# A Mamba-2 mixer stage with its convolution in super-tiles of 512 tokens instead of 256

## Chip, cores and metric

One Trainium2 chip, all 8 cores, one launch. The metric is device time of the slowest core in microseconds (us); the median over several executions is quoted.

## What is computed

One layer of a hybrid decoder. Each core takes one prompt sequence of 2048 tokens and 16 of the 128 sample sequences (4 new tokens each), 2112 token rows in all. The change touches only the Mamba-2 branch, cut here to what matters:

```python
xbc = silu(causal_conv(xbc, conv_w) + bias)          # 4 taps, 1536 channels
x   = (xh * dt[..., None])                           # 16 heads of 64
a_cs = cumsum(dt * a)                                # per chunk of 128 tokens
wmat = einsum(C, B)[:, None] * exp(segsum(a_cs))     # 128 x 128 per head
y_diag = einsum(wmat, x)
st  = einsum(B, exp(a_cs[-1] - a_cs), x)             # new state of the chunk
h   = h * exp(a_cs[-1]) + st                         # recurrence over 16 chunks
y_off = einsum(C, h_in, exp(a_cs))
y = (y_diag + y_off + xh * d_skip) * silu(z)
y = y * rsqrt(mean(y*y per group) + eps) * ssm_norm
```

## The kernel before

It is written by hand: five engine programs side by side, tied by semaphores, each with its instructions in a fixed order. Three phases follow each other: phase A (norm, projections, attention), **phase B (the mixer, the only one that changes)** and phase CDE (gates, output projection, MLP).

Phase B walks over 17 chunks: `ci` 0 to 15 are 128 prompt tokens each, `ci` 16 is the 64 sample rows. Inside the walk lies a second stream, the convolution, cut in units `(S, j)`. Before, a unit is 2 blocks of 128 channels times 256 tokens: 8 super-tiles `S` times 6 pairs `j`, 48 units. A unit runs through all engines:

- `conv_proj` (L1180, TensorE): the projection into PSUM bank "P".
- `raw` (L1413, ScalarE): copy to the SBUF buffer `rawb`.
- `halo` (L1731 and L1734, GpSimd): the three carried tokens go in at the head of `rawb`, its last three are kept.
- `conv_mm` (L1191, TensorE): four taps as matmuls with diagonal weights, into bank "Q".
- `tanh` (L1423, ScalarE).
- `conv_out` (L1565 and L1571, VectorE): into `xbcs`, double buffered by super-tile.

Nine units run ahead of the walk, mixed with its setup; then three per chunk (called p0, p1, p2 here) for chunks 0 to 12, and none for 13 to 16.

A chunk itself has these steps. VectorE: `outputs` (L1616, L1620), `add_state` (L1635), `gate` (L1628), then for the next chunk `dt_x` (L1583), `weights` in two halves (L1593) and `decay_x` (L1602), and `scaled` (L1643). ScalarE: `keep_cb`, four `exps` (L1433), `squares` (L1453), the copy of the state to bf16 (L1547), `keep_h0T`, `keep_m` (L1471). GpSimd: `decay_state` (L1758), `rstd` (L1741, L1745), and the fetch of a sample state (L1750). TensorE: `turn_m` of the chunk before (L1291, needs `scaled`), `ydiag` (L1230, L1234), `yoff` (L1248), `sample_out`, `states`, `turn_x` of the next chunk, `segs` (L1202, L1203) and `turn_h0` (L1267). `raw_rows` (L1281) comes in three of the last chunks. The order of TensorE in one chunk is: p0 `conv_proj`, `turn_m`, `ydiag`, `yoff`, `sample_out`, `states`, p1 `conv_proj`, `turn_x`, `segs` 0 and 1, p0 `conv_mm`, `segs` 2 and 3, p2 `conv_proj`, p1 `conv_mm`, `turn_h0`, p2 `conv_mm`. Seven PSUM banks are handed out in a ring in that order, so a step also waits for whoever has to empty the bank that was filled seven places earlier.

The decay exponents of a chunk reach `segs` as rows of a tile `md`: 16 transfers per chunk on SyncE's queue (L1145), into the one tile that there is, so they start when the `segs` of the chunk before are done.

Of the kernel before, what the change touches and what calls it, by code (L numbers as in the profile page):

```python
# [103 lines left out]
def build_program():  # L104
# [34 lines left out]
    with st:  # L139
# [42 lines left out]
        rawtm = arena[:, O_SPARE + 768:O_SPARE + 2304]  # L182
        O_UPD = O_SPARE + 2304
        gzd = nc.dram_tensor("gzd", [NT, D], BF16, kind="Internal").ap()

# [666 lines left out]
        def phase_B():  # L852
            A = Bump(arena, abf, [(O_UPD, O_SPARE + 4736), (O_G + 6144, O_G + 8448), (O_FREE, ARENA_WORDS)])
            o_xbcs = A.take(3072)
            xbcs = [A.bview(o_xbcs + i * 1536, 12 * 256).rearrange("p (b t) -> p b t", b=12) for i in range(2)]
            o_h0 = A.take(1024)
            h0b = [A.bview(o_h0 + i * 512, 1024).rearrange("p (a c) -> p a c", a=8) for i in range(2)]
            scv = rawtm
            o_ygz = A.take(2048)
            yb = A.fview(o_ygz, 1024)  # L860
            gz = [A.bview(o_ygz + 1024 + i * 512, 1024) for i in range(2)]
            dA3 = A.fview(o_ygz, 17 * 96).rearrange("p (t j h) -> p t j h", t=17, j=3)
            o_L = A.take(1024)
            Lb = A.bview(o_L, 2048)
            raws = A.bview(o_L, 12 * 112).rearrange("p (b c) -> p b c", b=12)
            wT = A.bf(2048)
            md = A.bf(2048)
            acs = A.bf(NT)
            Eall = A.f32(3 * 272).rearrange("p (j c) -> p j c", j=3)
            hst = A.f32(1024)  # L870
            hst_bf = A.bf(1024)
            o_xdt = A.take(1024)
            xdt = A.bview(o_xdt, 1024)
            xdd = A.bview(o_xdt + 512, 1024)
            dAx = A.fview(o_xdt, 1024)
            m_tm = A.bf(1024)
            h0T = A.bf(1024)
            r1 = [m_tm.bitcast(F32), h0T.bitcast(F32)]
            snw = A.f32(1024)
            rawb = [A.bf(528)[:, 0:518].rearrange("p (b t) -> p b t", b=2) for _ in range(2)]  # L880
            B_tm = A.bf(256).rearrange("p (g n) -> p g n", g=2)
            cbm = A.bf(256)
            xbss = A.bf(12 * 64).rearrange("p (b c) -> p b c", b=12)
            carry = A.bf(40)[:, 0:36].rearrange("p (b i) -> p b i", b=12)
            st8 = A.f32(16)
            yfm = A.f32(512)
            hout = A.fview(o_h0, 1024).rearrange("p (a c) -> p a c", a=8)
            NEGI = cb[0:96, B_NEGI:B_NEGI + 16]
            NEGS = cb[0:64, B_NEGS:B_NEGS + 64]
# [4 lines left out]
            PR = [(S, j) for S in range(8) for j in range(6)]  # L894
            pn = {x: n for n, x in enumerate(PR)}

            def seg_n(ci):
                return 4 if ci < 16 else 2
# [11 lines left out]
            def take(*x):  # L910
                unit[x] = len(unit)

            for n in range(9):
# [24 lines left out]
            take("Q", *PR[8])  # L938
            for ci in CH:
# [13 lines left out]
                if 13 <= ci < 16:  # L953
                    take("rs", ci - 13)
# [27 lines left out]
            md_in = landed("md_in", [(ci, h) for ci in CH for h in range(16)])  # L982
# [115 lines left out]
            class Chunk:  # L1098


                def __init__(self, ci):
# [16 lines left out]
                def X(self, blk):  # L1118
                    if self.sample:
                        return xbss[:, blk, :]  # L1120
                    l0 = (self.ci % 2) * 128
                    return xbcs[self.S % 2][:, blk, l0:l0 + 128]
# [6 lines left out]
            with nc.Block() as block:  # L1129
                @block.sync  # L1130
                def _(e):
# [21 lines left out]
                    sp.wait_ge(zeroed, "md")  # L1153
                    load_md(0)
                    sp.wait_ge(ac_lo, 4)
# [3 lines left out]
                    for ci in PC:  # L1159
                        if ci + 2 < 17:  # L1160
                            load_md(ci + 2)
                            load_gz(ci + 2)
                    sp.wait_ge(hout_set, 1)
                    e.dma_start(out=nsp.rearrange("(blk q) n -> q blk n", q=128), in_=hout).then_inc(*nsp_out.up("nsp"))
                    sp.wait_ge(raw_kept, 2)
                    for l in range(1, 4):
                        e.dma_start(out=ncs[:, l - 1, :], in_=rawtm[3 + l * 16:3 + (l + 1) * 16, :]).then_inc(*raw_out.up("s", l))
                    e.dma_start(out=ncp, in_=rawtm[0:3, :]).then_inc(*raw_out.up("p"))
# [3 lines left out]
                def _(e):  # L1172
                    pe = Eng(seen["pe"], e)

                    def conv_proj(S, j):
                        wait_bank(pe, "P", S, j)
                        for b in range(2):
                            blk = 2 * j + b
                            for kc in range(8):
                                i = e.matmul(bank("P", S, j)[:, b * 256:(b + 1) * 256], lhsT=wx[:, kc, blk * 128:(blk + 1) * 128],  # L1180
                                             rhs=hT[:, kc, S * 256:(S + 1) * 256], start=(kc == 0), stop=(kc == 7))
                        i.then_inc(*cproj.up(S, j))

                    def conv_mm(S, j):
# [4 lines left out]
                        for b in range(2):  # L1189
                            for i_ in range(4):  # L1190
                                i = e.matmul(bank("Q", S, j)[:, b * 256:(b + 1) * 256], lhsT=diagW[:, 2 * j + b, i_, :], rhs=rawb[sl][:, b, i_:i_ + 256],  # L1191
                                             start=(i_ == 0), stop=(i_ == 3))
                        i.then_inc(*cmm.up(S, j))

                    def segs(ci, qs):
                        c = Chunk(ci)
                        pe.wait_ge(md_in, ci, 15)
                        for q in qs:
                            hs = slice(q * c.hq, (q + 1) * c.hq)
                            out = bank("sg", ci, q)[c.rs, 0:512].rearrange("p (h l) -> p h l", h=c.hq)  # L1200
                            wait_bank(pe, "sg", ci, q)
                            e.matmul(out, lhsT=c.acs, rhs=c.md[:, hs, :], start=True, stop=False)  # L1202
                            e.matmul(out, lhsT=idb[c.rs, c.rs], rhs=c.NEG.unsqueeze(1).to_broadcast([c.R, c.hq, c.R]),  # L1203
                                     start=False, stop=True).then_inc(*seg_mm.up(ci, q))

                    def turn_x(ci):
                        c = Chunk(ci)
                        if ci < 16:
                            pe.wait_ge(xbc, c.S, 5)
# [1170 lines left out]
```

## Time and profile before

| | |
|---|---|
| time, median of 3 runs | 1383.39 us (lowest 1380.37) |
| span of the profiled execution, slowest core | 1377.8 us |
| spans of the 8 cores | 1364.7 to 1377.8 us |
| TensorE busy in the span | 1189.5 us (86%) |
| VectorE / ScalarE / GpSimd busy | 665.6 / 481.2 / 437.1 us |
| phase B | about 263 to 586 us of the span |

The span runs from the first to the last instruction of the slowest core. Line numbers such as L1180 are lines of the kernel before. "Idle before" an instruction is time in which its engine had nothing running, with what ended it; matmuls overlap, so that a group's busy time is less than count times duration.

### The profile page before, as it was taken

The page shows a single profiled execution, that of the slowest core. Times are in us where ns is not written, and L with a number is a line of the kernel's source. Part 1 is how long each engine was busy: PE and PEld are TensorE (multiplying, and loading weights), DVE is VectorE, ACT ScalarE, POOL GpSimd, SP SyncE. Part 2 cuts the span into 40 slices and gives each one's busy share as a digit, 9 for nine tenths or more (in the row PEclk, how much of TensorE's full clock was granted, in tenths as well). Part 3 has the DMA queues.
Part 4 walks back from the last instruction along what each step waited for, and adds up shares of the span by engine and source line. Part 5 has one row for each costly group of instructions (what it writes and reads, how often), then busy time and mean ns, then how long its engine had stood idle before and what let it go on. Part 6 is the DMA issues. An engine that isn't in the chain of part 4 may idle for free.

```text
span 1377.8 us, 24633 instructions; the slowest of 8 cores (1364.7 to 1377.8 us)
## 1 busy us (share of the span) xinstructions
PE 1189.5 (86%) x7954; PEld 644.3 (47%) x7954; DVE 665.6 (48%) x1198; ACT 481.2 (35%) x916; POOL 437.1 (32%) x611
## 2 busy tenths in 40 slices
PE   1647699798888886599989989989999999999995
PEld 0323264486677663344444435444444444444442
DVE  1243345458888885414434335542434334343356
ACT  3343334465776774421111224322121111111143
POOL 5311460203444343134233222224232332324342
PEclk9878789999999997699999999999999999999997
DMA  9893001202222326294574363243030321303023
GB/s 196 140 172 76 24 23 47 67 17 25 33 33 40 41 34 74 40 146 94 130 128 112 105 140 110 82 76 54 11 62 1 62 31 31 62 1 62 0 108 145
DMA packets 114257, 97.60 MB, mean 71 GB/s; under 512 B 38803, under 2 KB 95507, under 8 KB 114102
## 3 DMA queue, kind: packets, MB, share of 16 engines
q0 software_dynamic: 64592, 38.31, 21.7%
q1 hardware_dynamic: 49542, 57.73, 14.5%
q8 instruction: 68, 1.11, 0.3%
q14 instruction: 55, 0.45, 0.1%
HBM read 111.72 MB, written 24.43 MB: 99 GB/s over the span
## 4 chain that ended last, share of the span: by engine, by line
PE 50%; DMA 3%; issue 2%; DVE 1%; ACT 1%; POOL 0%; DVEq 0%; POOLq 0%; ACTq 0%; SPq 0%
PE bank L2039 16%; PE bank L2061 16%; PE bank L2021 4%; PE bank L1972 4%; PE bank L1980 4%; PE bank L1984 4%; DMA arena<-sssm 2%; PE bank L1976 2%; DMA arena<-xin 1%; DVE arena L2204 1%; PE bank L1993 1%; ACT arena L2126 0%; PE bank L2007 0%; DVE arena L2150 0%; ACT arena L2101 0%
## 5 line engine op out<-in xcount | busy, mean ns | idle before, releaser
L2204 DVE TENSOR_TENSOR arena<-arena,bank 128x512 f32<-128x512 f32 (+1 forms) x272 | 185.4, 686 | 272.1 <-PE bank L2061 270.6
L2039 PE MATMUL bank<-arena 128*128 128x512 bf16 (+1 forms) x1280 | 237.1, 342 | 12.3 <-ACT arena L2101 9.8
L2061 PE MATMUL bank<-arena 128*128 128x512 bf16 (+1 forms) x1088 | 245.1, 383 | 2.4 <-DVE arena L2204 2.4
L2237 POOL TENSOR_TENSOR arena<-arena 128x512 bf16<-128x512 bf16 (+1 forms) x160 | 141.5, 889 | 269.4 <-ACT arena L2101 269.2
L2101 ACT ACTIVATE arena<-bank 128x512 bf16<-128x512 f32 (+1 forms) x160 | 83.4, 523 | 329.6 <-PE bank L2039 323.1
L2039 PEld LDWEIGHTS bank<-arena 128*128 128x128 bf16 x1280 | 108.5, 98 | 136.7 <-issue 17.9
L2061 PEld LDWEIGHTS bank<-arena 128*128 128x128 bf16 (+1 forms) x1088 | 107.2, 99 | 132.1 <-issue 11.2
L1180 PE MATMUL bank<-arena 128*128 128x256 bf16 x768 | 94.3, 278 | 10.7 <-DVE arena L1583 6.1
L2252 POOL TENSOR_TENSOR arena<-arena 128x512 bf16<-128x512 f32 (+1 forms) x40 | 42.8, 1076 | 150.9 <-DVE arena L2141 127.7
L1180 PEld LDWEIGHTS bank<-arena 128*128 128x128 bf16 x768 | 75.1, 99 | 29.2 <-issue 16.6
L458 PE MATMUL bank<-arena 128*128 128x128 bf16 (+1 forms) x136 | 15.6, 286 | 68.4 <-DVE arena L676 68.4
L534 PE MATMUL bank<-arena 128*128 128x512 bf16 (+1 forms) x272 | 70.3, 420 | 1.7 <-DVE arena L736 1.7
L2021 PE MATMUL bank<-arena 128*128 128x512 bf16 (+1 forms) x272 | 63.3, 388 | 6.0 <-DVE arena L2175 5.3
L1980 PE MATMUL bank<-arena 128*128 128x512 bf16 (+1 forms) x320 | 64.3, 344 | 4.3 <-DVE arena L2150 4.3
L1191 PE MATMUL bank<-arena 128*128 128x256 bf16 x384 | 50.5, 274 | 19.4 <-POOL arena L1731 18.6
L1972 PE MATMUL bank<-arena 128*128 128x512 bf16 (+1 forms) x320 | 65.5, 349 | 1.1 <-PEq L1129 1.1
L1984 PE MATMUL bank<-arena 128*128 128x512 bf16 (+1 forms) x320 | 64.7, 346 | 0.0
L2141 DVE SCALAR_TENSOR_TENSOR arena<-arena,bank 128x512 f32<-128x512 bf16 (+1 forms) x40 | 23.8, 594 | 77.2 <-PE bank L1984 76.8
L2080 ACT ACTIVATE arena<-bank 128x512 bf16<-128x512 f32 (+1 forms) x40 | 20.9, 523 | 103.1 <-PE bank L1972 103.1
L1191 PEld LDWEIGHTS bank<-arena 128*128 128x128 bf16 x384 | 36.5, 98 | 29.7 <-issue 22.0
L468 PE MATMUL bank<-arena 128*128 128x512 bf16 (+1 forms) x160 | 36.8, 397 | 14.8 <-DMA arena<-w_in 12.1
L2150 DVE SCALAR_TENSOR_TENSOR arena<-arena,bank 128x128 f32<-128x128 f32 x128 | 34.5, 342 | 28.7 <-DMA arena<-sssm 28.7
(227 smaller groups left out, 1759.1 us busy)
## 6 DMA issues: line engine op xcount, KB each, us to landing
arena<-xin SPq DMA_DIRECT2D x32, 512.0 KB, 4.8
arena<-sssm SPq DMA_DIRECT2D x16, 512.0 KB, 5.3
nss<-arena SPq DMA_DIRECT2D x16, 512.0 KB, 3.5
arena<-w_up POOLq DMA_DIRECT2D x8, 1024.0 KB, 9.3
arena<-w_down POOLq DMA_DIRECT2D x8, 1024.0 KB, 13.3
yout<-arena SPq DMA_DIRECT2D x16, 512.0 KB, 2.6
gzd<-arena SPq DMA_DIRECT2D x16, 256.0 KB, 2.0
arena<-sssm POOLq DMA_DIRECT2D x16, 256.0 KB, 5.4
```

Source lines behind the costliest of these rows:

```text
L534: i = e.matmul(bank("z", t, half)[0:rows, :], lhsT=hT[:, kc, t * 128:t * 128 + rows], rhs=wz[:, kc, half * 512:(half + 1) * 512], start=(k ...
L1180: i = e.matmul(bank("P", S, j)[:, b * 256:(b + 1) * 256], lhsT=wx[:, kc, blk * 128:(blk + 1) * 128], rhs=hT[:, kc, S * 256:(S + 1) * 256], ...
L1191: i = e.matmul(bank("Q", S, j)[:, b * 256:(b + 1) * 256], lhsT=diagW[:, 2 * j + b, i_, :], rhs=rawb[sl][:, b, i_:i_ + 256], start=(i_ == 0 ...
L1972: i = e.matmul(bank("gA", it)[:, 0:n], lhsT=wga[ws][:, kc, bs], rhs=hT[:, kc, c0:c0 + n], start=(kc == 0), stop=(kc == 7))
L1980: i = e.matmul(bank("gB", it)[:, 0:n], lhsT=wgb[ws][:, kc, bs], rhs=hT[:, kc, c0:c0 + n], start=(kc == 0), stop=(kc == 7))
L1984: i = e.matmul(bank("pB", it)[:, 0:n], lhsT=wob[ws][:, kc, bs], rhs=moT[:, kc, c0:c0 + n], start=(kc == 0), stop=(kc == 7))
L2021: i = e.matmul(banks[half][0:rows, :], lhsT=mgT[:, kc, t * 128:t * 128 + rows], rhs=wo[:, kc, half * 512:(half + 1) * 512], start=(kc == 0 ...
L2039: i = e.matmul(banks[6 + f % 2][:, 0:n], lhsT=wup[p % 2][:, kc, f * 128:(f + 1) * 128], rhs=hT[:, kc, c0:c0 + n], start=(kc == 0), stop=(k ...
L2061: i = e.matmul(banks[down_bank[m]][0:rows, :], lhsT=upT[k % 2][:, f, j0:j0 + rows], rhs=wdn[p % 2][:, f, half * 512:(half + 1) * 512], sta ...
L2101: e.activation(out=rl[f % 2][:, 0:n], in_=banks[6 + f % 2][:, 0:n], func=AF.Relu).then_inc(*rl_set.up(k, f))
L2204: e.tensor_tensor(out=x1[0:rows, t, hs], in0=x1[0:rows, t, hs], in1=banks[down_bank[m]][0:rows, :], op=ALU.add).then_inc(*x1_add.up(p, t, ...
L2237: e.tensor_tensor(out=upT[k % 2][:, f, 0:n], in0=rl[f % 2][:, 0:n], in1=rl[f % 2][:, 0:n], op=ALU.mult).then_inc(*up_set.up(k, f))
```

## The change

- A unit of the convolution is one block of 128 channels times 512 tokens: 4 super-tiles times 12 blocks, again 48 units. Each `conv_proj` is 8 matmuls of 512 columns instead of 16 of 256; `conv_mm`, `tanh` and the second half of `conv_out` halve their instruction count too.
- A super-tile must be complete before its first chunk, so 15 units run ahead of the walk instead of 9, and three per chunk follow for chunks 0 to 10 instead of 0 to 12. `raw_rows` and the first weight fetch for the next phase move one chunk earlier.
- The decay rows are written once to DRAM, `segs` gets a packed operand (51 rows in each half of the partitions), and `md` has two buffers filled two chunks ahead by two transfers per chunk.
- `weights` writes in place over the exponentials.
- `decay_x` moves from VectorE to GpSimd, between the `halo` of p1 and of p2; `rstd` moves behind the `halo` of p2.
- `scaled` moves on VectorE from before the `conv_out` of p1 and p2 to behind both.

```diff
-            PR = [(S, j) for S in range(8) for j in range(6)]
+            PR = [(S, j) for S in range(4) for j in range(12)]
+            AHEAD = 15
...
-                k = 3 * (ci + 3) + n
+                k = AHEAD + 3 * ci + n
...
                     def load_md(ci):
                         c = Chunk(ci)
-                        sp.wait_ge(ac_lo, ci // 4)
-                        if ci:
-                            sp.wait_ge(seg_mm, ci - 1, seg_n(ci - 1) - 1)
-                        for h in range(16):
-                            src = acs[h:96:32, c.c0:c.c0 + c.R]
-                            dst = md[16 + h:96:32, h * 128:h * 128 + c.R]
-                            e.dma_start(out=dst, in_=src).then_inc(*md_in.up(ci, h))
+                        sp.wait_ge(acd_out, 2)
+                        if ci >= 2:
+                            sp.wait_ge(seg_mm, ci - 2, seg_n(ci - 2) - 1)
+                        for d in range(2):
+                            e.dma_start(out=c.md[48 + 64 * d:51 + 64 * d],
+                                        in_=acsd.rearrange("j (q d h) t -> j q d h t", q=2, d=2)[:, :, d, :, c.c0:c.c0 + c.R]).then_inc(*md_in[ci % 2].up(ci, d))
...
                     def conv_proj(S, j):
                         wait_bank(pe, "P", S, j)
-                        for b in range(2):
-                            blk = 2 * j + b
-                            for kc in range(8):
-                                i = e.matmul(bank("P", S, j)[:, b * 256:(b + 1) * 256], lhsT=wx[:, kc, blk * 128:(blk + 1) * 128],
-                                             rhs=hT[:, kc, S * 256:(S + 1) * 256], start=(kc == 0), stop=(kc == 7))
+                        for kc in range(8):
+                            i = e.matmul(bank("P", S, j)[:, :], lhsT=wx[:, kc, j * 128:(j + 1) * 128],
+                                         rhs=hT[:, kc, S * 512:(S + 1) * 512], start=(kc == 0), stop=(kc == 7))
...
                     def segs(ci, qs):
...
-                            e.matmul(out, lhsT=c.acs, rhs=c.md[:, hs, :], start=True, stop=False)
-                            e.matmul(out, lhsT=idb[c.rs, c.rs], rhs=c.NEG.unsqueeze(1).to_broadcast([c.R, c.hq, c.R]),
+                            e.matmul(out, lhsT=idb[:, c.rs], rhs=c.NEG.unsqueeze(1).to_broadcast([128, 4, c.R]), start=True, stop=False)
+                        for q in qs:
+                            ks = slice(64 * (q % 2), 64 * (q % 2) + 51)
+                            e.matmul(bank("sg", ci, q)[c.rs, 0:4 * c.R].rearrange("p (h l) -> p h l", h=4), lhsT=c.acs[ks], rhs=c.md[ks, q // 2],
                                      start=False, stop=True).then_inc(*seg_mm.up(ci, q))
...
                         if ci < 16:
                             weights(ci + 1, range(1, 2))
-                            if ci < 15:
-                                decay_x(ci + 1)
-                        scaled(ci)
                         if pair_of(ci, 1):
                             conv_out(*pair_of(ci, 1))
                         if pair_of(ci, 2):
                             conv_out(*pair_of(ci, 2))
+                        scaled(ci)
...
                         if pair_of(ci, 1):
-                            halo(*pair_of(ci, 1))
+                            head(*pair_of(ci, 1))
+                            tail(*pair_of(ci, 1))
+                        if ci < 15:
+                            decay_x(ci + 1)
+                        if pair_of(ci, 2):
+                            head(*pair_of(ci, 2))
+                            tail(*pair_of(ci, 2))
                         rstd(ci)
-                        if pair_of(ci, 2):
-                            halo(*pair_of(ci, 2))
```

## Rows read from the trace of the kernel before

**Rows 1.** The page's first line.
```profile
span 1377.8 us, 24633 instructions; the slowest of 8 cores (1364.7 to 1377.8 us)
```

**Rows 2.** Busy time by stretch: stretch, its length, engines, clock, DMA.
```profile
263.00:310.00 47.00, 41.92 (x442) 34.80 (x442) 21.70 (x55) 28.65 (x66) 10.84 (x31) 0.93 0.16 36
...
390.00:410.00 20.00, 17.03 (x180) 13.76 (x178) 16.89 (x30) 13.99 (x29) 9.71 (x15) 1.00 0.20 28
...
530.00:550.00 20.00, 10.70 (x79) 6.59 (x78) 9.90 (x14) 7.02 (x13) 8.01 (x9) 0.67 0.76 91
```

**Rows 3.** Timeline of VectorE: the start of `outputs` in chunks 0, 13, 15 and 16.
```profile
317.26 0.68 DVE L1616 TENSOR_TENSOR arena<-bank,arena 128x512 f32<-128x512 f32 x1
...
520.49 0.68 DVE L1616 TENSOR_TENSOR arena<-bank,arena 128x512 f32<-128x512 f32 x1
...
559.85 0.69 DVE L1616 TENSOR_TENSOR arena<-bank,arena 128x512 f32<-128x512 f32 x1 [3.11 <-PE bank L1248]
...
576.79 0.68 DVE L1616 TENSOR_TENSOR arena<-bank,arena 64x512 f32<-64x512 f32 x1 [6.81 <-PE bank L1251]
```

**Rows 4.** Timeline of one steady chunk (ci 5), all engines, start and length.
```profile
397.20 0.69 DVE L1616 TENSOR_TENSOR arena<-bank,arena 128x512 f32<-128x512 f32 x1 [1.12 <-PE bank L1248]
...
402.39 1.22 DVE L1583 TENSOR_TENSOR arena<-bank,arena 128x1024 bf16<-128x1024 bf16 x1
...
403.52 0.68 DVE L1593 TENSOR_TENSOR arena<-arena 128x1024 bf16<-128x1024 bf16 x1
...
403.76 1.91 PE L1180 MATMUL bank<-arena 128*128 128x256 bf16 x16 [0.51 <-DVE arena L1583]
...
404.12 0.29 DVE L1565 TENSOR_SCALAR arena<-arena 128x512 bf16<-128x512 bf16 x1
...
404.52 0.88 DVE L1571 SCALAR_TENSOR_TENSOR arena<-bank,arena 128x256 bf16<-128x256 f32 x2
...
405.50 1.04 PE L1191 MATMUL bank<-arena 128*128 128x256 bf16 x8
...
405.91 1.22 DVE L1602 TENSOR_TENSOR arena<-arena 128x1024 bf16<-128x1024 bf16 x1
...
406.25 1.46 POOL L1745 TENSOR_TENSOR arena<-arena 128x2 f32<-128x2 f32 x1 [0.21 <-POOL arena L1741]
...
406.97 0.84 ACT L1423 ACTIVATE arena<-bank,arena 128x256 bf16<-128x256 f32 x2 [0.58 <-PE bank L1191]
...
407.70 1.05 ACT L1547 CAST arena<-arena 128x1024 bf16<-128x1024 f32 x1
...
407.81 1.42 DVE L1643 SCALAR_TENSOR_TENSOR arena<-arena 128x512 bf16<-128x512 f32 x2 [0.69 <-POOL arena L1745]
...
408.11 1.04 PE L1191 MATMUL bank<-arena 128*128 128x256 bf16 x8 [1.12 <-POOL arena L1731]
...
411.18 0.22 PE L1230 MATMUL bank<-arena 128*128 128x128 bf16 x1
...
412.71 0.69 DVE L1616 TENSOR_TENSOR arena<-bank,arena 128x512 f32<-128x512 f32 x1 [1.12 <-PE bank L1248]
```

**Rows 5.** Timeline of TensorE: two projections among the units ahead of the walk.
```profile
298.48 1.91 PE L1180 MATMUL bank<-arena 128*128 128x256 bf16 x16
...
301.11 1.91 PE L1180 MATMUL bank<-arena 128*128 128x256 bf16 x16
```

**Rows 6.** Timeline of the last chunks: the wait for `md`, and the next phase's start.
```profile
548.06 0.59 PE L1202 MATMUL bank<-arena 96*128 96x512 bf16 x1 [5.48 <-DMA arena<-arena]
...
586.18 3.57 PE L1972 MATMUL bank<-arena 128*128 128x512 bf16 x8 [1.13 <-PEq L1129]
```

**Rows 7.** Groups by line and form: count, busy us, mean ns of one.
```profile
L1758 POOL TENSOR_TENSOR arena<-arena 128x1024 f32<-128x1024 f32 x16 | 30.5, 1904 | 14.7 <-PE bank L1248 14.7
...
L2237 POOL TENSOR_TENSOR arena<-arena 128x512 bf16<-128x512 bf16 x128 | 132.8, 1038 | 231.7 <-ACT arena L2101 231.6
...
L736 DVE SCALAR_TENSOR_TENSOR arena<-arena,bank 128x512 bf16<-128x512 bf16 x32 | 22.0, 687 | 42.7 <-ACT arena L646 42.7
```

More of the change, by code:

```diff
@@ L861, in phase_B @@
[L861 to L871, printed above, removed]
@@ L884, in phase_B @@
[L884 to L889, printed above, removed]
+            S1 = Bump(arena, abf, [(O_SPARE + 768, O_SPARE + 4736)])
+            S2 = Bump(arena, abf, [(O_G + 6144, O_G + 8448)])
+            S3 = Bump(arena, abf, [(O_FREE, ARENA_WORDS)])
@@ new lines, in phase_B @@
+            o_ygz = S1.take(2048)
+            yb = S1.fview(o_ygz, 1024)
+            gz = [S1.bview(o_ygz + 1024 + i * 512, 1024) for i in range(2)]
+            dA3 = S1.fview(o_ygz, 17 * 96).rearrange("p (t j h) -> p t j h", t=17, j=3)
+            xbss = S1.bf(12 * 64).rearrange("p (b c) -> p b c", b=12)
+            snw = S1.f32(1024)
+            hst = S2.f32(1024)
+            o_L = S2.take(1024)
+            Lb = S2.bview(o_L, 2048)
+            raws = S2.bview(o_L, 12 * 112).rearrange("p (b c) -> p b c", b=12)
@@ new lines, in phase_B @@
+            B_tm = S2.bf(256).rearrange("p (g n) -> p g n", g=2)
+            cbm = S2.bf(256)
+            o_xb = S3.take(6144)
+            xbcs = [S3.bview(o_xb + i * 3072, 12 * 512).rearrange("p (b t) -> p b t", b=12) for i in range(2)]
+            acs = S3.bview(o_xb + 3072, NT)
+            scv = S3.fview(o_xb + 3072 + 1056, 1536)
+            yfm = S3.fview(o_xb, 512)
+            hout = S3.fview(o_xb + 512, 1024).rearrange("p (a c) -> p a c", a=8)
+            rawtm = S3.fview(o_xb + 1536, 1536)
@@ new lines, in phase_B @@
+            h0b = [S.bf(1024).rearrange("p (a c) -> p a c", a=8) for S in (S3, S1)]
+            md = [S3.bf(1024) for _ in range(2)]
+            acs2 = S3.bf(NT)
+            Eall = S3.f32(3 * 272).rearrange("p (j c) -> p j c", j=3)
+            hst_bf = S3.bf(1024)
+            o_xdt = S3.take(1024)
+            xdt = S3.bview(o_xdt, 1024)
+            xdd = S3.bview(o_xdt + 512, 1024)
+            dAx = S3.fview(o_xdt, 1024)
+            m_tm = S3.bf(1024)
+            h0T = S3.bf(1024)
+            r1 = [m_tm.bitcast(F32), h0T.bitcast(F32)]
@@ L891, in phase_B @@
+            rawb = [S3.bf(516)[:, 0:515] for _ in range(2)]
+            carry = S3.bf(40)[:, 0:36].rearrange("p (b i) -> p b i", b=12)
+            st8 = S3.f32(16)
+            SEL = cb[:, B_NEGI:B_NEGI + 8]
+            NEGS = cb[:, B_NEGS:B_NEGS + 64]
             CH = range(17)
@@ L911, in take @@
                 unit[x] = len(unit)
-            for n in range(9):
+            for n in range(AHEAD):
                 take("P", *PR[n])
@@ L937, in phase_B @@
             take("cb", 0)
-            take("Q", *PR[8])
+            take("Q", *PR[AHEAD - 1])
             for ci in CH:
@@ L1153, in _ @@
                     sp.wait_ge(zeroed, "md")
+                    sp.wait_ge(ac_lo, 4)
+                    for j in range(3):
+                        e.dma_start(out=acsd[j], in_=acs[32 * j:32 * j + 16, :]).then_inc(*acd_out.up(j))
+                    for d in range(2):
+                        for j in range(3):
+                            r0 = 64 * d + 16 * j
+                            e.dma_start(out=acs2[r0:r0 + 16, :], in_=acs[32 * j:32 * j + 16, :]).then_inc(*ac2_in.up(d, j))
+                        e.dma_start(out=acs2[64 * d + 48:64 * d + 51, :], in_=acs[16:96:32, :]).then_inc(*ac2_in.up(d, 3))
                     load_md(0)
-                    sp.wait_ge(ac_lo, 4)
                     load_gz(0)
@@ L1188, in conv_mm @@
                         pe.wait_ge(raw_set, S, j)
[L1189 to L1192, printed above, removed]
+                        for i_ in range(4):
+                            i = e.matmul(bank("Q", S, j)[:, :], lhsT=diagW[:, j, i_, :], rhs=rawb[sl][:, i_:i_ + 512],
+                                         start=(i_ == 0), stop=(i_ == 3))
                         i.then_inc(*cmm.up(S, j))
@@ L1295, in _ @@
                     pe.wait_ge(diag_set, "diagD")
-                    for n in range(9):
+                    for n in range(AHEAD):
                         conv_proj(*PR[n])
@@ L1697, in _ @@
                     weights(0, range(2))
-                    decay_x(0)
-                    conv_out(*PR[8])
+                    conv_out(*PR[AHEAD - 1])
                     for ci in CH:
```

156 lines of the change are left out of this document (72 added, 84 removed).

## The prediction

> **What bounds the kernel now.** First the span, 1377.8 us [rows 1], and where phase B lies in it: the next phase's first matmul starts at 586.18 [rows 6]. Phase B has three parts. The start of `outputs` is a good mark of a chunk. Ahead of the walk: up to 317.26. The 13 chunks that carry convolution: 317.26 to 520.49, 203.2 us. The rest: chunks 13 and 14 take 39.4 us together and chunk 15 takes 16.9, and from the last `outputs` to the next phase are 9.4 us [rows 3].
>
> In a steady chunk no engine is full: of 20 us TensorE is busy 17.0, VectorE 16.9, ScalarE 14.0, GpSimd 9.7 [rows 2]. So the period, 412.71 - 397.20 = 15.51 us [rows 4], is that of a loop through several engines, and it has to be followed instruction by instruction. I give times from the chunk's start at 397.20. VectorE goes through `outputs`, `add_state`, `gate` and `dt_x` (5.19 to 6.41). The last one empties the bank for the projection of p2, which starts at 6.56 after an idle of 0.51. Then `conv_mm` of p1 (8.30), and that of p2 only at 10.91, 1.12 idle on L1731: the `halo` of p2 stands behind `rstd` on GpSimd, which stands behind `squares`. `scaled` is done at 12.03, the chunk's next `turn_m` finds it ready, and `ydiag` starts at 13.98; `outputs` follows 1.53 later. VectorE is idle 1.12 before it. What bounds it is thus the round `outputs` - `dt_x` - p2 projection - `halo` of p2 - `conv_mm` - `ydiag` - `outputs`. In the last chunks another wait is the last: for `md`, 5.48 us once [rows 6].
>
> **Part 1, wider units.** 16 matmuls of 256 columns take 1.91 us to the end of the last [rows 4, 5]; twice the columns in half the instructions is the same number of columns, and the weight loads lie beside the matmuls already. I put the projection and the taps at nothing. Bounds: 0.05 us gained or lost per unit, 2 us in all. ScalarE's `tanh` becomes one instruction of about 0.6 (two took 0.84). `conv_out` ends with one of 0.69 (L736, the same kind on 512 columns [rows 7]) where two took 0.88 (L1571 [rows 4]). Both shorten the loop below by some 0.2.
>
> **Part 2, more units ahead.** Two projections in a row start 2.63 us apart there [rows 5]. 48 units stay 48, but six of them move ahead of the walk, where TensorE is the bound already (41.9 of 47 us busy [rows 2]): 6 x 2.63 = 15.8 us more, bounds 15 and 17. They cover the packed transfers, which start when `ac_lo` is done and have 20 us. In turn chunk 0 loses `decay_x` from the VectorE work ahead of its `outputs`, 1.2 us (L1602 [rows 4]). Chunk 0 starts at 317.26 + 15.8 - 1.2 = 331.9.
>
> **Part 3, `md`.** In steady chunks its 16 transfers are hidden. With two buffers the waits in chunks 13 and 14 go, and one in chunk 0. What is late next there stands under part 6.
>
> **Part 4, `decay_x` on GpSimd.** VectorE loses 1.22 [rows 4]. GpSimd has no row of this form; L1758 has 1024 elements in f32 for 1.90, L2237 has 512 in bf16 for 1.04 [rows 7]. Bounds 1.5 and 2.5; I take 2.0, between L1758 and twice L2237. It can start at `dt_x`'s end, 6.4, and the `halo` of p2 is behind it: 8.5 to 9.3 instead of behind `rstd`. So the 1.12 idle of `conv_mm` p2 goes: TensorE can start it at 9.6, after `turn_h0`. `rstd` now waits for `decay_x` and for the last copy of p2, and ends at about 11, before its user needs it.
>
> GpSimd and VectorE get in each other's way: `rstd`'s second instruction took 1.46 where it ran beside VectorE's `decay_x` [rows 4]; it started at 406.25 and ended 0.58 after `decay_x` did. Beside the new `decay_x` run the two `weights` and the first half of p0's `conv_out`. If GpSimd waits for them, `decay_x` ends at 9.2 instead of 8.4; if VectorE waits for it, the second `weights` ends at 9.9 instead of 8.6. VectorE has nothing to do at that time before `tanh` of p1 is there, so I take 0.1 for it in the period, bounds 0 and 1.0. The Trainium skill, SBUF — State Buffer, section "Who interferes with whom", says that a VectorE instruction with two SBUF inputs and a GpSimd instruction that reads SBUF exclude each other for their whole length, and whichever was first blocks the other; by that rule the row above is VectorE blocking GpSimd, and the other direction is in no row here.
>
> **Part 5, `scaled` last.** This is the step that decides. `scaled` now waits for `conv_out` of p2, and `turn_m` - `ydiag` - `yoff` - `outputs` wait for `scaled`. The new chain, from the chunk's start: `dt_x` and the p2 projection as before, `conv_mm` of p1 at 8.30, `tanh` of p1 9.6 to 10.15 (9.77 before [rows 4]), then on ScalarE the state's copy, 1.0 (L1547 [rows 4]), to 11.15, `tanh` of p2 to 11.75. `conv_out` of p2: 11.85 to 12.94 (0.4 from the start of L1565 to that of L1571 [rows 4], then 0.69). `scaled` 12.85 to 14.27 (1.42 [rows 4]). The last four transposes of `turn_m` some 0.1 later, `ydiag` at 14.63, `outputs` 1.53 after that: 16.16. TensorE is done with the next p0 projection at 12.2 and idles 2 us. With the 0.1 of part 4 a steady chunk takes **16.2 us**, against 15.51. The bounds are 15.5 (ScalarE and the semaphores 0.7 faster than I have them) and 17.1. Eleven of them: 178.2 us. Before, thirteen took 203.2. That is 25.0 less.
>
> **Part 6, chunks without convolution.** Now six, 11 to 16. Without waits for `md`, by the same walk through the queues: `segs` at 3.2, four exponentials until about 6.7 to 7.6, depending on the clock, `squares` until 8.2 to 9.2, `decay_x` on GpSimd until 9.0 to 9.6, `rstd` 1.2 more, `scaled` until 12, then `turn_m`, `ydiag` and `yoff` at the lower clock, which the granted 0.67 of this part shows [rows 2]: 3 us. I take 15.0 for a chunk, bounds 14.1 and 16. For chunk 15 to 16 the 16.9 stays, plus 0.1, and the end stays 9.4. From chunk 11: 4 x 15.0 + 17.0 + 9.4 = 86.4, where 65.7 stood from chunk 13.
>
> The packing of `segs` lets two matmuls of 51 rows stand in different halves of the array. In steady chunks TensorE then only waits longer for `dt_x`. The Trainium skill, TensorEngine Tiling (Array Packing), section "Key Properties", says that tiles work in parallel but that a change of the mode drains the engine; by it the sum would move by a few tenths per light chunk either way.
>
> **Sum.** 331.9 + 178.2 + 86.4 = 596.5 against 586.2: 10.3 us more. Phase CDE I leave as it is; its first weights come earlier, and it waited for none. 1377.8 + 10.3 = 1388.1 for the span; the median of the runs is 5.6 above the profiled span, so 1393.7.
>
> **Rivals.**
> - *The loop closes faster.* `tanh` and `conv_out` of p2 are not the last; VectorE is. It has 12.0 of work left in a chunk and 1.9 from the end of `scaled` to `outputs`, 14.3 with small losses. For it: VectorE at 84% looks like the bound, and 1.2 are taken off it. Against it: the rows give three idle stretches that come on top. Chunks 11 x 14.3 = 157.3, light ones 14.1: 14.6 - 45.9 + 17.1 = -14.2, so 1369.
> - *TensorE's floor.* The period falls to what TensorE does, 15.51 less its idle 1.9, 13.6, and light chunks to 13: 14.6 - 53.6 + 12.2 = -26.8, so 1357. It needs `scaled` off the path, which the order forbids. Slightly more, and it is a gain of over 2%.
> - *The shared access of GpSimd and VectorE (slower by over 2%).* GpSimd's `decay_x` takes 2.5, holds back `conv_out` of p0 and `weights`, is held back itself, and `halo` of p2 comes at 10.5. Then `tanh` of p2 moves by 1 us or more. From a period of 17.6 on (11 x 17.6 = 193.6, -9.6) with light chunks of 16 (+24.7) it is 14.6 - 9.6 + 24.7 = +29.7: 1413. Against it: VectorE's slack of 1.5 us.
> - *It does nothing.* What the fewer waits give equals what the six early units and the longer chain cost: steady chunks at 15.5, which gives +2.6, 1386. It lies within the forecast's surroundings.
> - *The clock.* With 2 us idle in one piece per chunk TensorE could be granted the lower level in steady chunks. Against it: its busy share stays at 13.6 of 16.2, 84%, beside the 85% at which the rows show 1.00 [rows 2]. With 27 us of TensorE's work per chunk at the lower level it would cost over 100 us.
>
> **Chances.** The forecast, 1386 to 1402 with "does nothing" in it: 0.55. The faster loop, 1362 to 1382: 0.22. TensorE's floor, 1350 to 1360: 0.07. The shared access, 1403 to 1425: 0.13. The clock: 0.03. The range 1360 to 1410 leaves out the floor, the clock, and the upper half of the shared access. 2% is 27.7 us, about what a measurement of this kernel can tell from no change: faster 0.08, same 0.80, slower 0.12.
>
> **What would show it.** Ahead of the walk: six more units at 2.6 each. Steady chunks: `outputs` to `outputs` at 16.2, `turn_m` idle on VectorE's `scaled` for about 2 us, no wait of `conv_mm` on GpSimd over 0.5, VectorE idle before `conv_out` of p1. `decay_x` on GpSimd at 2.0. Light chunks at 15 with no wait for a transfer. I would be wrong if `turn_m` doesn't wait (first rival), if VectorE's `weights` or GpSimd's `halo` start late by over a microsecond (third), or if the granted clock falls below 1.00 in the steady part.

## The result and the profile after

The changed kernel takes 1395.82 us (median of 5 runs) against 1384.01 of the kernel before on the same chip; the ratio is 1.0095, 95% interval 1.0069 to 1.012. (One run in five of each kernel fell in a slower state of the chip, near 1518 us; the ratios leave such runs out.) So the change makes the kernel slower by some 12 us, and the forecast was 1393.7 with +10.3.

The page after, of its slowest core. It is another core than before (0 here, 1 there), so I compare starts within phase B and not places in the span.

```profile
span 1392.6 us, 23201 instructions; the slowest of 8 cores (1379.8 to 1392.6 us)
...
PE 1191.9 (86%) x7382; PEld 587.0 (42%) x7382; DVE 668.8 (48%) x1134; ACT 473.9 (34%) x870; POOL 456.5 (33%) x628
```

There are 1432 instructions less. The weight loads (PEld), which run beside the matmuls, are busy 57 us less (587.0 where it was 644.3); no other engine is less busy by more than 8 us, and TensorE's matmuls are 2.4 us busier. Fewer and wider instructions did not buy time on the engines that the round goes through; the loss has to be read from the waits. The start of `outputs` (now L1614) in chunks 0, 1, 2, 10, 11, 12, 15 and 16, VectorE, which answers to [rows 3]:

```profile
335.24 0.69 DVE L1614 TENSOR_TENSOR arena<-bank,arena 128x512 f32<-128x512 f32 x1 [0.57 <-PE bank L1258]
...
351.39 0.69 DVE L1614 TENSOR_TENSOR arena<-bank,arena 128x512 f32<-128x512 f32 x1 [1.90 <-PE bank L1258]
...
367.54 0.69 DVE L1614 TENSOR_TENSOR arena<-bank,arena 128x512 f32<-128x512 f32 x1 [1.90 <-PE bank L1258]
...
498.13 0.69 DVE L1614 TENSOR_TENSOR arena<-bank,arena 128x512 f32<-128x512 f32 x1 [1.90 <-PE bank L1258]
...
515.29 0.69 DVE L1614 TENSOR_TENSOR arena<-bank,arena 128x512 f32<-128x512 f32 x1 [2.91 <-PE bank L1258]
...
530.21 0.69 DVE L1614 TENSOR_TENSOR arena<-bank,arena 128x512 f32<-128x512 f32 x1 [3.11 <-PE bank L1258]
...
574.99 0.69 DVE L1614 TENSOR_TENSOR arena<-bank,arena 128x512 f32<-128x512 f32 x1 [3.11 <-PE bank L1258]
...
591.35 0.68 DVE L1614 TENSOR_TENSOR arena<-bank,arena 64x512 f32<-64x512 f32 x1 [7.15 <-PE bank L1261]
```

A steady chunk takes 351.39 to 367.54, 16.15 us, where it was 15.51 [rows 4]; nine of the eleven take just that. Chunk 3 takes 17.53 and chunk 10 17.16. The chunks without convolution take 14.92, and the last interval, from chunk 15 to 16, 16.36.

One steady chunk on all engines, from its `outputs` at 417.37, for comparison with [rows 4]:

```profile
422.57 1.22 DVE L1592 TENSOR_TENSOR arena<-bank,arena 128x1024 bf16<-128x1024 bf16 x1
...
423.93 1.89 PE L1189 MATMUL bank<-arena 128*128 128x512 bf16 x8 [0.66 <-DVE arena L1592]
424.00 2.15 POOL L1739 TENSOR_TENSOR arena<-arena 128x1024 bf16<-128x1024 bf16 x1 [3.17 <-DVE arena L1592]
424.30 1.99 DVE L1573 TENSOR_SCALAR arena<-arena 128x512 bf16<-128x512 bf16 x1
...
426.97 1.03 PE L1199 MATMUL bank<-arena 128*128 128x512 bf16 x4
427.07 0.68 DVE L1600 TENSOR_TENSOR arena<-arena 128x1024 bf16<-128x1024 bf16 x1
...
427.42 1.03 ACT L1555 CAST arena<-arena 128x1024 bf16<-128x1024 f32 x1
427.67 0.29 DVE L1573 TENSOR_SCALAR arena<-arena 128x512 bf16<-128x512 bf16 x1
...
428.36 0.69 ACT L1432 ACTIVATE arena<-bank,arena 128x512 bf16<-128x512 f32 x1
...
429.15 0.29 DVE L1573 TENSOR_SCALAR arena<-arena 128x512 bf16<-128x512 bf16 x1 [0.34 <-ACT arena L1432]
429.55 0.75 DVE L1581 SCALAR_TENSOR_TENSOR arena<-bank,arena 128x512 bf16<-128x512 f32 x1
...
430.22 1.40 DVE L1641 SCALAR_TENSOR_TENSOR arena<-arena 128x512 bf16<-128x512 f32 x2
...
431.10 0.38 PE L1301 MATMUL bank<-arena 128*128 128x128 bf16 x4 [1.38 <-DVE arena L1641]
431.77 0.38 PE L1301 MATMUL bank<-arena 128*128 128x128 bf16 x4 [0.28 <-DVE arena L1641]
```

Read it as a chain from below. `outputs` of the next chunk (433.52) waits for TensorE, whose `turn_m` (L1301) waits 1.38 and 0.28 for `scaled` (L1641). `scaled` follows `conv_out` of p2 without a gap; that waited for `tanh` of p2 (428.36), and that for the copy of the state (427.42) ahead of it on ScalarE. `conv_mm` of p2 (426.97, 9.60 of the chunk) is 1.3 earlier than before and gains nothing. The other thing to see is VectorE's L1573 at 424.30: 1.99 us for an instruction that takes 0.29 elsewhere. It ends 0.14 after GpSimd's `decay_x` (L1739), beside which it runs.

### The profile page after: what moved, and what is told of

It reads as the page before. It is cut to its first block, busy times and chain, and to the rows that moved or that the text cites. A ratio compares the mean times of both kernels' runs of the same rounds, so it can differ in the third digit from the quotient of the medians.

```text
span 1392.6 us, 23201 instructions; the slowest of 8 cores (1379.8 to 1392.6 us)
## 1 busy us (share of the span) xinstructions
PE 1191.9 (86%) x7382; PEld 587.0 (42%) x7382; DVE 668.8 (48%) x1134; ACT 473.9 (34%) x870; POOL 456.5 (33%) x628
## 3 DMA queue, kind: packets, MB, share of 16 engines
q1 hardware_dynamic: 49128, 58.36, 14.6%
## 4 chain that ended last, share of the span: by engine, by line
PE 49%; DMA 4%; DVE 1%; issue 1%; ACT 1%; POOL 0%; SPq 0%; DVEq 0%; POOLq 0%; ACTq 0%
PE bank L2054 16%; PE bank L2076 16%; PE bank L2036 4%; PE bank L1987 3%; PE bank L1995 3%; PE bank L1999 3%; DMA arena<-sssm 3%; PE bank L1991 2%; DMA arena<-xin 1%; DVE arena L2219 1%; DVE arena L2165 1%; PE bank L2008 0%; PE bank L2022 0%; ACT arena L2141 0%; ACT arena L2116 0%
## 5 line engine op out<-in xcount | busy, mean ns | idle before, releaser
L2054 PEld LDWEIGHTS bank<-arena 128*128 128x128 bf16 x1280 | 108.4, 98 | 136.9 <-issue 18.3
L1189 PE MATMUL bank<-arena 128*128 128x512 bf16 x384 | 94.0, 389 | 10.7 <-DVE arena L1592 6.5
L458 PE MATMUL bank<-arena 128*128 128x128 bf16 (+1 forms) x136 | 15.6, 286 | 69.1 <-DVE arena L676 69.1
L1189 PEld LDWEIGHTS bank<-arena 128*128 128x128 bf16 x384 | 37.1, 100 | 58.2 <-issue 18.9
L1301 PE MATMUL bank<-arena 128*128 128x128 bf16 (+1 forms) x136 | 15.4, 248 | 50.3 <-DVE arena L1641 49.8
L1199 PE MATMUL bank<-arena 128*128 128x512 bf16 x192 | 50.0, 383 | 4.7 <-POOL arena L1725 3.5
L1739 POOL TENSOR_TENSOR arena<-arena 128x1024 bf16<-128x1024 bf16 x16 | 34.3, 2146 | 54.5 <-DVE arena L1592 54.5
```

Source lines behind the costliest of these rows:

```text
L1189: i = e.matmul(bank("P", S, j)[:, :], lhsT=wx[:, kc, j * 128:(j + 1) * 128], rhs=hT[:, kc, S * 512:(S + 1) * 512], start=(kc == 0), stop=( ...
L1199: i = e.matmul(bank("Q", S, j)[:, :], lhsT=diagW[:, j, i_, :], rhs=rawb[sl][:, i_:i_ + 512], start=(i_ == 0), stop=(i_ == 3))
L2054: i = e.matmul(banks[6 + f % 2][:, 0:n], lhsT=wup[p % 2][:, kc, f * 128:(f + 1) * 128], rhs=hT[:, kc, c0:c0 + n], start=(kc == 0), stop=(k ...
```

## The experiments

Each number is the ratio to the kernel before, on the same chip, with its 95% interval. "Period" is `outputs` to `outputs` in the steady part, read from core 1.

**e1, `scaled` ahead of the other two `conv_out` again.**

```diff
+                        scaled(ci)
                         if pair_of(ci, 1):
                             conv_out(*pair_of(ci, 1))
                         if pair_of(ci, 2):
                             conv_out(*pair_of(ci, 2))
-                        scaled(ci)
```

> The changed kernel with one step undone: scaled stands again before the conv_out of p1 and p2. Theory (the end of scaled sets the round): rstd ends at 11.0 of the chunk, scaled at 12.5, outputs of the next chunk at 14.7, so the steady period falls from 16.15 to about 14.7 us and the time by 11 x 1.45 = 16 us, to about 1380 us. Rival (GpSimd and VectorE holding each other up set it): the period stays at 16 or more and the time at 1395.

Measured: 0.9954 (0.9936 to 0.9972), period 14.50. This single move is worth 1.4% and turns the loss into a small gain. My theory had the direction and nearly the size (14.7); the chunk shows a bound that it didn't have:

```profile
430.02 2.00 DVE L1573 TENSOR_SCALAR arena<-arena 128x512 bf16<-128x512 bf16 x1
...
434.15 1.41 DVE L1641 SCALAR_TENSOR_TENSOR arena<-arena 128x512 bf16<-128x512 f32 x2 [0.68 <-POOL arena L1751]
...
437.60 0.68 DVE L1614 TENSOR_TENSOR arena<-bank,arena 128x512 f32<-128x512 f32 x1
```

VectorE has one gap of 0.68 in the whole chunk. With `scaled` earlier it is nearly full, and the 1.7 us in which `decay_x` holds it should now count; e3 looks at that.

**e2, `decay_x` back on VectorE, `scaled` still last.** Besides the place of the instruction, here and ahead of chunk 0, nothing changes:

```diff
                             weights(ci + 1, range(1, 2))
+                            if ci < 15:
+                                decay_x(ci + 1)
...
-                        if ci < 15:
-                            decay_x(ci + 1)
```

> The changed kernel with decay_x back on VectorE, scaled still last. Theory (scaled sets the round; what GpSimd holds up falls into VectorE's wait for tanh): the steady period stays at 16.15 within 0.1; chunks without convolution and the first one gain a few tenths each, 3 us in all, 1392 us. Rival (the shared access costs): the first half of conv_out p0 is no longer held for 1.7 us, and the period falls by about that, 1377 us.

Measured: 1.006 (1.0038 to 1.0081), period 16.15 in every steady chunk, 14.35 in three of the four without convolution (14.66 in the other). Here is L1573 in the same place:

```profile
432.73 0.29 DVE L1573 TENSOR_SCALAR arena<-arena 128x512 bf16<-128x512 bf16 x1
...
434.39 1.22 DVE L1609 TENSOR_TENSOR arena<-arena 128x1024 bf16<-128x1024 bf16 x1
...
441.96 0.69 DVE L1623 TENSOR_TENSOR arena<-bank,arena 128x512 f32<-128x512 f32 x1 [1.90 <-PE bank L1258]
```

0.29 instead of 1.99: the holding goes with `decay_x` on GpSimd, and it is real time, as the second `weights` starts at 7.98 of the chunk here and at 9.70 in the changed kernel. The period doesn't move, to the last digit: 1.7 us of VectorE are given back and 1.22 put on, all inside its waits for `tanh` of p1 and p2. So `decay_x` on GpSimd was neither gain nor loss in steady chunks; it cost 0.57 in each of the last ones, where `rstd` stood behind it, and 1.2 ahead of chunk 0.

**e3, both.** 

> The changed kernel with scaled first (as in e1) and decay_x on VectorE (as in e2). In e1 VectorE is the bound: 14.50 us a chunk with only 0.7 idle, and its first half of conv_out p0 is held for 1.7 us by decay_x on GpSimd. Theory (with scaled off the path the shared access is now on it): -1.7 held, +1.2 for decay_x on VectorE, so 14.0 to 14.2, unless scaled now waits longer for rstd behind the copies of p2; chunks without convolution 14.35 as in e2; in sum 5 to 7 us under e1, about 0.990 of the kernel before. Rival (GpSimd is the better place, the holding is only a way of recording): the period rises by the 1.2 of work to 15.2 or more, 8 us over e1.

Measured: 0.9914 (0.9893 to 0.9934), period 14.47. The time is what my theory gave; the period is not (14.0 to 14.2), by the exception that it named. VectorE has 0.5 less to bear (1.7 held against 1.22 of work), but its gap for `rstd` grew from 0.68 to about 1.3, since `rstd` stands behind the last copy of p2's `halo`, which waits for the projection. That took it back. Phase B is 3.3 us shorter than in e1 (core 1), mostly from the last chunks (about 14.35 against 14.92) and chunk 0 (1.3 us sooner).

**e5, `scaled` between the two.** 

> The changed kernel with scaled between the conv_out of p1 and of p2. Theory (what counts is when scaled ends): it ends at about 12.75 of the chunk instead of 14.25, outputs follows 1.9 later: period 14.6 to 14.7, as in e1. Rival (any conv_out ahead of scaled costs its full round through ScalarE): 15.4.

Measured: 0.9976 (0.9956 to 0.9996), period 14.66. One `conv_out` ahead of `scaled` costs 0.15, two cost 1.65, though each is 1.07 of work. The first fills the 0.68 for which `scaled` waits on `rstd` in e1, so `scaled` starts only 0.3 later (11.35 of the chunk, 11.04 in e1). The second moves it to 12.85, by 1.5: 1.07 of its own and 0.4 in which it waits for `tanh` of p2. The chunk of e5 that starts at 403.68, core 1:

```profile
413.97 0.29 DVE L1573 TENSOR_SCALAR arena<-arena 128x512 bf16<-128x512 bf16 x1
...
415.03 1.40 DVE L1641 SCALAR_TENSOR_TENSOR arena<-arena 128x512 bf16<-128x512 f32 x2
```

**e6, the kernel before with `scaled` last, and nothing else.**

```diff
-                        scaled(ci)
                         if pair_of(ci, 1):
                             conv_out(*pair_of(ci, 1))
                         if pair_of(ci, 2):
                             conv_out(*pair_of(ci, 2))
+                        scaled(ci)
```

> The kernel before with one step of the change alone: scaled behind the conv_out of p1 and p2. Theory: conv_mm of p2 is still held to 10.9 by the halo behind rstd, conv_out of p2 ends at 14.4, scaled at 15.8, outputs at 17.6: +2.1 us in each of 13 chunks, 27 us, 1411 us. Rival (VectorE's sum of work sets the round, so the order on it is free): 15.5 stays, 1384 us.

Measured: 1.0176 (1.0158 to 1.0194), period 17.55: 2.04 more, where 2.1 was worked out. So the step costs 2.0 in the old surroundings and 1.65 in the new ones. The periods of the two (17.55 and 16.15) lie 1.4 apart. Of these 0.5 are the wider units, as e4 with 256 tokens takes 16.61; the other 0.9 come with the rest of the change, in which the new order on GpSimd frees `conv_mm` of p2 by 1.3. So that step did help, behind the dearer one.

**e4, units of 256 tokens in the changed kernel.** Nine units ahead and 13 chunks with convolution again, all else as changed (`xbcs` at half its size, the aliased buffers beside it).

> The changed kernel with units of 2 blocks x 256 tokens again, nine ahead of the walk and 13 chunks with convolution; packed decay rows, decay_x on GpSimd and scaled last all stay. Theory (width only moves units ahead and shortens tanh and conv_out): period about 16.5, 13 of them; six units fewer ahead (-15.6) and two chunks without convolution fewer (-30), in sum about 11 us under the changed kernel, 1384 us. Rival (the wider matmuls make each chunk shorter by over 1 us): period 17.2 or more, 1394 us or above.

Measured: 1.0097 (1.0075 to 1.0119), as the changed kernel. The period was as worked out, 16.61, but five of the 13 chunks took 17.8 to 18.1 instead. The stretch of one of these, core 1 (length, PE, PEld, DVE, ACT, POOL, clock, DMA), after that of a chunk of 16.6:

```profile
334.77:351.39 16.62, 13.70 (x151) 10.57 (x148) 13.79 (x23) 10.81 (x22) 7.41 (x12) 1.00 0.24 34
351.00:368.50 17.50, 14.58 (x145) 11.54 (x144) 13.79 (x22) 10.93 (x23) 7.68 (x11) 0.94 0.22 33
```

The granted clock is 0.94 in the second: TensorE had idled 1.8 us for `scaled` and went on at the lower level. The first has the same 1.8 us idle and kept 1.00. Apart from such chunks the width is worth 0.46 a chunk in this order (16.61 against 16.15), through the shorter `tanh` and `conv_out`; in sum this run can't separate it, e9 and e10 do.

**e9 and e10, what the round allows.** Both take e3 and put `rstd` between the head and the tail of p2's `halo`; e10 does so with units of 256.

```diff
                         if pair_of(ci, 2):
                             head(*pair_of(ci, 2))
-                            tail(*pair_of(ci, 2))
                         rstd(ci)
+                        if pair_of(ci, 2):
+                            tail(*pair_of(ci, 2))
```

> e3 and on GpSimd the order: head of p2, rstd, tail of p2, so that neither the halo waits for rstd nor rstd for the projection of p2. Theory: VectorE has 13.3 us of work a chunk, TensorE 13.6; the period falls to 13.7 (bounds 13.5 and 14.1), 0.985 of the kernel before. Rival (rstd isn't what scaled waits for then, squares is): as e3.

> The order of e9 with units of 256 tokens, nine ahead and 13 chunks with convolution. Theory (width moves six units of 2.6 us ahead of the walk and saves 0.3 to 0.4 a chunk, so it is a loss in sum): period 13.9 to 14.1, phase B 10 us shorter than e9, 0.977 of the kernel before, faster than it by about 32 us. Rival (wider units are what frees the period): period 14.7 or more, no faster than e9.

Measured: e9 0.9924 (0.9904 to 0.9944), period 14.16 to 14.33; e10 **0.9801 (0.9783 to 0.982)**, period 14.30. e9 missed its 13.7. TensorE was busy 47.6 of 50 us there, which is 13.6 a chunk as worked out; but it still waits 0.65 for `dt_x` before the projection of p2, and `scaled` waits 0.69 for `rstd`. Which of the two keeps the period at 14.2 no run shows. In the same order the width makes next to no difference to a chunk (14.2 to 14.3 against 14.3; the rows are e10's, core 1) and costs the six units ahead:

```profile
400.69 0.68 DVE L1628 TENSOR_TENSOR arena<-bank,arena 128x512 f32<-128x512 f32 x1
...
414.98 0.68 DVE L1628 TENSOR_TENSOR arena<-bank,arena 128x512 f32<-128x512 f32 x1
```

From the first projection to the next phase (9.4 us after the last `outputs` of 545.82) e10 takes 294 us and e9 309, core 1 in both. All of that lies ahead of chunk 0 (53.8 against 68.6): a chunk without convolution takes as long here (14.2 to 14.6) as one with it, so carrying convolution in two chunks fewer gives nothing back. e10 beats both kernels: 27 us under the one before.

**e12, the packed decay rows alone** (with weights in place and the new layout; order and units as before).

> Of the whole change the packed decay rows, weights in place and the new layout alone: 256-token units, nine ahead, decay_x on VectorE, scaled first, rstd ahead of the halo of p2, as before. Theory (in steady chunks the transfers are hidden and the halo behind rstd is the bound): period 15.5 as before; chunk 0 loses 2.4, the chunks without convolution 10 in sum, 12 us less, 0.991 of the kernel before. Rival (packing speeds segs up in the steady part too): period 15.1 or less, 0.987 or less.

Measured: 0.9923 (0.9895 to 0.9951). Period 15.51, chunk 0 15.51 where it was 17.88, and the chunks 13 and 14 14.3 each where they were 18.4 and 20.95. This is the part of the change that pays, and in the old order it pays only where a chunk is short or the first.

**e11, the halo alone.** In the kernel before, the head of p2's `halo` goes ahead of `rstd`. This takes away the wait of 1.12 that bounds the round.

```diff
+                        if pair_of(ci, 2):
+                            head(*pair_of(ci, 2))
                         rstd(ci)
                         if pair_of(ci, 2):
-                            halo(*pair_of(ci, 2))
+                            tail(*pair_of(ci, 2))
```

> The kernel before with one edit: on GpSimd the head of p2 goes ahead of rstd (its tail stays behind). Theory (the round before had two bounds close together): the 1.12 wait for the halo goes, but then the 16 transfers are late, 10.9 us of issue from the end of segs and the landing behind it: the period falls only to 15.2 to 15.4, TensorE waits at segs for the transfer, 0.998 of the kernel before. Rival (the transfers are hidden anyway): 14.3 as in e10, 16 us less, 0.988.

Measured: 1.015 (1.0082 to 1.0217), slower by 1.5%. Period 16.9 to 17.3 in most of the steady part. Both theories had it faster, so both are wrong in direction. The wait for the transfers that mine named is there, but it is 2.7 to 3.1 us long. The transfers of a chunk and what waits for them, core 1:

```profile
390.62 0.38 PE L1202 MATMUL bank<-arena 96*128 96x512 bf16 x1 [2.71 <-DMA arena<-arena]
...
393.48 10.96 SPq L1145 DMA_DIRECT2D arena<-arena  x16
...
402.83 0.97 POOL L1758 DMA_DIRECT2D arena<-sssm  x1
...
407.88 0.38 PE L1202 MATMUL bank<-arena 96*128 96x512 bf16 x1 [3.08 <-DMA arena<-arena]
```

`segs` starts 3.4 us after the last issue ends (404.44), and the round through the transfers, 390.62 to 407.88, is the period of 17.26. In the kernel before `segs` starts 1.7 us after, and GpSimd's fetch of the sample state is issued after the last transfer, not before it:

```profile
403.32 10.94 SPq L1145 DMA_DIRECT2D arena<-arena  x16
...
414.47 0.97 POOL L1750 DMA_DIRECT2D arena<-sssm  x1
...
415.97 0.38 PE L1202 MATMUL bank<-arena 96*128 96x512 bf16 x1
```

**e13, e11 with the fetch behind `rstd`**, 11.5 us after `outputs` instead of 1.4.

> e11 with GpSimd's fetch of the sample state (256 KB) moved from in front of p1's halo to behind rstd, so that it is issued some 9 us later in the chunk. In e11 the fetch is issued while the last of the 16 transfers are, and segs waits 3.4 us from the end of their issue; before it was issued behind them and segs started 1.7 us after. Theory (the fetch is in front of the last transfers on the DMA engines): the wait shrinks by over a microsecond and the period falls to 15.2 to 15.8. Rival (the landing is late for another reason): the period stays at 17.

Measured: 0.9954 (0.9937 to 0.9971), period mostly 15.0 to 15.4:

```profile
393.02 0.97 POOL L1758 DMA_DIRECT2D arena<-sssm  x1
393.02 7.46 SPq L1145 DMA_DIRECT2D arena<-arena  x11
...
401.71 0.38 PE L1202 MATMUL bank<-arena 96*128 96x512 bf16 x1 [1.14 <-DMA arena<-arena]
...
408.67 0.97 POOL L1758 DMA_DIRECT2D arena<-sssm  x1
```

The wait is 1.14: `segs` still waits for the transfers, but moving one fetch took the ratio from 1.015 to 0.9954. Two chunks still took 17.0. Their waits for the transfers were 1.75 and 1.62, and the granted clock was 0.90 in both, with TensorE busy 1.3 us longer than in a neighbour:

```profile
347.98:363.06 15.08, 13.80 (x144) 11.14 (x144) 13.21 (x25) 10.64 (x22) 6.51 (x11) 1.00 0.26 39
363.06:380.17 17.11, 15.14 (x144) 11.57 (x145) 13.46 (x25) 10.86 (x22) 5.29 (x11) 0.90 0.23 34
```

## Why the prediction was right, and where it missed

Phase B, from its first projection to the next phase's first matmul, grew on core 1 from 322.6 to 334.8 us, +12.3; the forecast had +10.3. Its parts:

| | forecast | measured |
|---|---|---|
| to `outputs` of chunk 0 | +14.6 | +16.2 |
| chunks with convolution | 178.2 - 203.2 = -25.0 | 180.3 - 203.2 = -22.9 |
| from there to the next phase | 86.4 - 65.7 = +20.7 | 84.7 - 65.7 = +19.0 |

The three parts miss by +1.6, +2.1 and -1.7. That the sum is off by 2.0 only is in part luck, as the last miss takes back most of another.

**Part 1 held for the matmuls.** Wider ones are not faster. The projection of a unit takes 1.89 instead of 1.91, and units ahead come every 2.59 us instead of 2.63.

```profile
311.58 1.89 PE L1189 MATMUL bank<-arena 128*128 128x512 bf16 x8
...
314.17 1.89 PE L1189 MATMUL bank<-arena 128*128 128x512 bf16 x8
```

The one `tanh` takes 0.69 and the end of `conv_out` 0.75, where I had 0.6 and 0.69. The two together shorten the loop by 0.46 (e4), not by 0.2.

**Part 2 was 1.6 short.** The six units cost what they should (6 x 2.59 = 15.5), but I took 1.2 off for `decay_x`, which left VectorE's work ahead of chunk 0. It was not gained. The rows:

```profile
330.62 2.99 DVE L1600 TENSOR_TENSOR arena<-arena 128x1024 bf16<-128x1024 bf16 x2
330.91 2.15 POOL L1739 TENSOR_TENSOR arena<-arena 128x1024 bf16<-128x1024 bf16 x1 [5.97 <-DVE arena L1592]
```

The two `weights` took 1.28 together before; beside `decay_x` on GpSimd they take 2.99. In chunk 0 nothing covers that, and `outputs` is late by as much as the move gave. e2, without it, comes to chunk 0 1.2 us sooner (68.6 after the first projection instead of 69.9).

**Part 4 was right for the period and open on the mechanism.** `decay_x` takes 2.15, I had 2.0. I left open whether VectorE would be held, and said that its wait for `tanh` of p1 would cover it. It is held by 1.7 us, and that uses the wait up: the second `weights` starts at 9.70 of the chunk, `conv_out` of p1 at 10.30 with no idle before it, 0.1 after its `tanh`. What is left is the 0.34 before `conv_out` of p2. So two of my signs misled: VectorE was not idle before `conv_out` of p1, and `weights`, at 8.11 before, is late by 1.6, which I had named as the sign of the third rival. The period did not follow it (e2). The Trainium skill, SBUF — State Buffer, "Who interferes with whom", counts `tensor_scalar` among the VectorE instructions that can contend with GpSimd, and says that whichever was issued first blocks the other for its whole length. The trace agrees: L1573, a `tensor_scalar`, was issued 0.3 after GpSimd's instruction and ended 0.14 after it.

**Part 5, the step that decides, held in detail.** The chain was worked out to 16.16, and 16.15 is measured; `conv_out` of p2 at 11.78 (11.85), `scaled` at 12.85 (12.85). e1, e5 and e6 confirm it by moving that one step. What it missed is 2.4 us in two chunks (core 0). In chunk 3 the second half of `conv_out` p2 began 0.35 late, the wait of `turn_m` grew to 1.73, and the granted clock fell; this is the chunk's stretch against a steady one:

```profile
366.00:382.00 16.00, 13.45 (x109) 6.91 (x107) 13.39 (x19) 10.48 (x19) 7.52 (x11) 1.00 0.25 35
383.60:401.00 17.40, 14.49 (x109) 7.83 (x107) 13.38 (x19) 10.47 (x19) 7.76 (x11) 0.93 0.23 32
```

In chunk 10, whose follower has no projection to fill the wait, so that it is 3.11 long, the clock fell too (0.89 from 500 to 515). I had named the clock as a rival of over 100 us or nothing, and its fall in the steady part as a sign of being wrong; it came as 1.0 us in two places, and as 1.2 or more in five chunks of e4. Late starts of that kind, 0.3 to 0.4 us once or twice, are in most of the kernels (chunk 8 of the kernel before took 15.90); what they are is open.

**Part 6** came to 14.92 for a chunk against 15.0, and the last interval to 15.6 to 16.4 against 17.0. The `md` waits are gone, as e12 shows by itself. The two `segs` matmuls of 51 rows run side by side, together in the time that one of 96 rows took before (0.38):

```profile
421.16 0.39 PE L1213 MATMUL bank<-arena 51*128 51x512 bf16 x2
```

What a change between the two forms costs no run separates.

**The rivals.** The faster loop needed `scaled` off the path, and e1 is just that: 14.50, where 14.3 was worked out for it. The shared access held VectorE for about as long as the third rival said, but `halo` of p2 was not late, and e2 shows the period to be the same without it. TensorE's floor was not reached by any run; e9, with 13.6 of TensorE's work in a chunk, takes 14.2. (In its sum, light chunks at 13 give +12.7 by the terms of part 6, not +12.2; nothing hangs on it.) "It does nothing" had steady chunks at 15.5 and +2.6 us; they are at 16.15, and the interval leaves 1 out. By the runs the packed rows, with `weights` in place and the new layout, give 0.8% (e12) and the early `halo` 1.2% (e12 to e10); `scaled` last takes 1.4% (e1 to the changed kernel), the six early units 1.2% (e10 to e9) and `decay_x` on GpSimd about 0.4% (e2, and e1 to e3). These overlap and need not add up: the early `halo` is a gain only with the packed rows, and a loss of 1.5% without them (e11). But they are four effects of some 10 us or more each, not none.

## What to carry to other kernels

When a step is moved behind others on its engine, take what those others wait for and how long they run, and set it against the wait that the step had anyway: one `conv_out` ahead of `scaled` filled a wait and cost 0.15 us a chunk; the second found none left, waited for the last `tanh` of the chunk and cost 1.5 more. Larger units in a pipeline are paid with more work ahead of the loop; the matmuls, which already ran one behind the other, gained nothing from them, and shorter work on ScalarE and VectorE helps only where these are on the path (0.46 a chunk in one order, next to nothing in the other). Before one wait is taken out of a round, ask for the next: here it was a transfer, and removing the first wait alone made the kernel 1.5% slower.

## What was not expected of the hardware

- An instruction of VectorE that takes 0.29 us (L1573, 128x512 bf16, SBUF to SBUF) took 1.99 and 2.00 beside a GpSimd instruction of 2.15 that reads and writes SBUF; the second of two `weights` (two SBUF inputs, 0.68) took about 2.4. The first steps of `outputs` (L1614, L1618), which read PSUM, kept their 0.69 beside GpSimd's `decay_state` of 1.90.
- With a 256 KB fetch issued 1.6 us before the last of 16 small transfers had left SyncE's queue, the matmul that needs them started 3.4 us after that (e11); with the fetch issued 0.2 us behind it, 1.7 us (before), and 7.5 us ahead of it, 1.2 us (e13).
- The granted clock was 1.00 in most steady chunks with TensorE idle 1.38 us in one piece, and fell in the chunk where that piece was 1.73. The length of the piece alone does not decide it: in e4 it was 1.78 in eleven of 13 chunks, and the clock fell to 0.91 or 0.92 in three of these and stayed at 0.99 or 1.00 in the others.
